# A two-layer encoder on one core: unit loads for the last expert, fewer routing steps, alpha x added earlier, output products in alternating row groups, pool tables laid out by partition

## What was changed

The pieces of the last expert of layer 1 become two loads of two units for gate and single units for up and down (before, only down came in units). The routing does its comparisons in one table of 64 and reduces it in one instruction, and folds the tests for the best group and the chosen experts into the products that follow. All four alpha x sums of layer 0's output move ahead of `project_out(0)` and start the accumulation. The products of `q_cum` with the states alternate between the two heads of a pair, which lie in different halves of the rows. Two fillers get shorter. The pool tables and the pool weights are stored in DRAM as one contiguous run for each partition.

```diff
--- before.py
+++ after.py
@@ -98,8 +98,10 @@
         units = MATRIX_UNITS
         if layer == 0 and matrix < RING // MATRIX_UNITS:
             units = 2
-        elif layer == 0 and matrix < RING // MATRIX_UNITS + 2 or layer == 1 and matrix == TURN_UNITS // MATRIX_UNITS - 1:
+        elif layer == 0 and matrix < RING // MATRIX_UNITS + 2:
             units = 1
+        elif layer == 1 and matrix >= TURN_UNITS // MATRIX_UNITS - 3:
+            units = 2 if matrix == TURN_UNITS // MATRIX_UNITS - 3 else 1
         for first in range(0, MATRIX_UNITS, units):
             yield MATRIX_UNITS * matrix + first, units
 
@@ -209,6 +211,7 @@
             pool[tok, g, tok] -= 1.0
 
     pool = np.concatenate([pool[P * s:P * (s + 1), :, lo:hi] for s, (lo, hi) in enumerate(map(reached, range(NT)))])
+    pool = np.ascontiguousarray(pool.reshape(NT, P, -1).transpose(1, 0, 2)).reshape(P, -1)
     return {"consts": c, "mix_consts": mix, "gla_keep": keep, "bucket_onehot": onehot, "pool_windows": pool}
 
 
@@ -236,6 +239,7 @@
         "w_in_units": np.stack([by_partition(w_in[:, col:col + 256]).reshape(P, UNIT) for col in W_IN_COLS]),
         "w_out_units": np.stack([by_partition(w_out[2 * P * n:2 * P * (n + 1)]).reshape(P, UNIT) for n in range(W_OUT_UNITS)]),
         "gate_rows": rows,
+        "w_pool_unit": np.ascontiguousarray(np.asarray(inputs["w_pool"])[0].reshape(4, 2, P, POOL_W).transpose(2, 0, 1, 3)).reshape(P, UNIT),
         "router_columns": router_columns(inputs["w_router"]),
     }
 
@@ -295,9 +299,10 @@
         mean_var = cut(4).rearrange("p (t s) -> p t s", t=NT)
         ln_rstd = cut(2)
         affinity, select, routed, gates = (cut(32).rearrange("p (t e) -> p t e", t=NT) for _ in range(4))
-        rt32 = [cut(32) for _ in range(3)]
+        rt32 = [cut(32) for _ in range(2)]
+        better = cut(64)
         rt16 = [cut(16) for _ in range(4)]
-        rt8 = [cut(8) for _ in range(8)]
+        rt8 = [cut(8) for _ in range(7)]
 
 
 
@@ -516,8 +521,8 @@
                     sp.dma_start(norm_par[i][:, n, :], A[a][layer, which].partition_broadcast(P)).then_inc(norm_in[i], 16)
 
             load_norm(1)
-            sp.dma_start(pool_m, A["pool_windows"].rearrange("(s p) g t -> p s g t", p=P)).then_inc(landed[SLOT_WINDOWS], 16)
-            sp.dma_start(w_pool, A["w_pool"][0].rearrange("g (k p) n -> p g k n", p=P)).then_inc(landed[SLOT_W_POOL], 16)
+            sp.dma_start(ring[:, SLOT_WINDOWS, 0:scale_at], A["pool_windows"]).then_inc(landed[SLOT_WINDOWS], 16)
+            sp.dma_start(ring[:, SLOT_W_POOL, :], A["w_pool_unit"]).then_inc(landed[SLOT_W_POOL], 16)
             for first, stop, dst in scales:
                 sp.dma_start(dst, A["pool_scale"][0, POOL_W * first:POOL_W * stop].partition_broadcast(P)).then_inc(scale_in, 16)
             load_norm(2)
@@ -583,7 +588,7 @@
             def add_input(t, h):
 
                 pe.wait_ge(x_in[t], 16)
-                mm(acc[t][h][:, :], alpha_ident, x_sb[:, t, HALF * h:HALF * (h + 1)], start=False, stop=False)
+                mm(acc[t][h][:, :], alpha_ident, x_sb[:, t, HALF * h:HALF * (h + 1)], start=True, stop=False)
 
             def mm_split(dst, lhs, rhs, start, stop):
 
@@ -718,19 +723,19 @@
 
             pe.wait_ge(states_ready, 3)
             for t in range(NT):
-                for head in range(GLA_HEADS):
-                    hp, h = divmod(head, 2)
-                    rows = slice(GLA_DK * h, GLA_DK * (h + 1))
+                for hp in range(2):
                     cols = slice(P * (2 * t + hp), P * (2 * t + hp + 1))
-                    o = bank[2 + h]
-                    mm(o[:, cols], masked[:, 2 * t + hp, h, :], gla_v[:, t, GLA_DV * head:GLA_DV * (head + 1)], start=True, stop=False)
-                    inter = [(n, d, c) for n in (2 * t, 2 * t + 1)
-                             for d, c in ((0, n - 1), (1, NCHUNK - 2 - n)) if c >= 0]
+                    for h in range(2):
+                        head = 2 * hp + h
+                        mm(bank[2 + h][:, cols], masked[:, 2 * t + hp, h, :], gla_v[:, t, GLA_DV * head:GLA_DV * (head + 1)], start=True, stop=False)
+                    inter = [(n, d, c) for d in (1, 0) for n in (2 * t, 2 * t + 1) for c in ((n - 1, NCHUNK - 2 - n)[d],) if c >= 0]
                     final = {n: (n, d, c) for n, d, c in inter}
                     for n, d, c in inter:
-                        last = mm(o[CHUNK * (n % 2):CHUNK * (n % 2 + 1), cols],
-                                  q_cum[rows, 2 * d + hp, CHUNK * n:CHUNK * (n + 1)],
-                                  states[rows, 2 * d + hp, c, :], start=False, stop=(n, d, c) == final[n])
+                        for h in range(2):
+                            rows = slice(GLA_DK * h, GLA_DK * (h + 1))
+                            last = mm(bank[2 + h][CHUNK * (n % 2):CHUNK * (n % 2 + 1), cols],
+                                      q_cum[rows, 2 * d + hp, CHUNK * n:CHUNK * (n + 1)],
+                                      states[rows, 2 * d + hp, c, :], start=False, stop=(n, d, c) == final[n])
                 last.then_inc(gla_o_psum, 1)
             project(9)
 
@@ -788,7 +793,7 @@
                             cols = slice(D * kk + HALF * h, D * kk + HALF * (h + 1))
                             last = mm_split(acc[t][h][:, :], [o[:, k, P * t:P * (t + 1)] for o in (xT_r, xT_low_r)],
                                             [slot_r[slot][:, cols] for slot in (high_slot(u), MIX_SLOT[u])],
-                                            k == 0, k == KD - 1)
+                                            False, k == KD - 1)
                     if between and t == 0:
                         between()
                     if n == W_OUT_UNITS - 1:
@@ -812,25 +817,25 @@
             pe.wait_ge(pT_ready, 2)
             transpose_output(0, bank[6])
             diff_values(1)
+            add_input(1, 0)
             diff_scores(3)
+            add_input(1, 1)
+            for h in range(2):
+                add_input(0, h)
             pe.wait_ge(oT_low, 1)
             transpose_output(1, bank[6])
             project_out(0)
             pe.wait_ge(oT_low, 2)
             diff_transpose(2)
-            add_input(0, 0)
             diff_values(2)
             project_out(1)
             pe.wait_ge(diff_out_ready, 1)
             pe.wait_ge(s_ready, NT * DIFF_HEADS)
             transpose_output(2, bank[4])
             diff_transpose(3)
-            add_input(0, 1)
-            add_input(1, 0)
             diff_values(3)
 
             def last_transposes():
-                add_input(1, 1)
                 pe.wait_ge(diff_out_ready, 2)
                 transpose_output(3, bank[5])
 
@@ -946,7 +951,7 @@
                 pe.wait_ge(T_dve, 1 + 3 * layer)
                 partial_logits(1)
                 fold_logits(1).then_inc(logits_psum, 1)
-                keep_busy(bank[6], 22)
+                keep_busy(bank[6], 18)
 
                 pe.wait_ge(routed_ready, layer + 1)
                 mm(bank[5][:, 0:NE], rank_tri, routed[:, 0, :], start=True, stop=True)
@@ -956,7 +961,7 @@
                 mm(bank[6][:, 0:NE], ones, routed[:, 1, :], start=False, stop=True).then_inc(count_psum, 1)
                 first = first_turn * NE + layer
                 gather(first)
-                keep_busy(bank[4], 3)
+                keep_busy(bank[4], 2)
                 transpose_gathered(first)
                 keep_busy(bank[4], 3)
                 more = more_rounds_of(pe, layer)
@@ -1446,12 +1451,11 @@
 
             def count_better(count, values):
 
-                greater, equal = (r.rearrange("p (t a b) -> p t a b", t=NT, a=4) for r in rt32[1:3])
+                greater, equal = (better[:, 32 * w:32 * (w + 1)].rearrange("p (t a b) -> p t a b", t=NT, a=4) for w in range(2))
                 v.tensor_tensor(greater, bc(values, 2, 4), bc(values, 3, 4), ALU.is_gt)
                 step(v.tensor_tensor(equal, bc(values, 2, 4), bc(values, 3, 4), ALU.is_equal))
                 step(v.tensor_tensor(equal, equal, bc(earlier.rearrange("p (a b) -> p a b", a=4), 1, NT), ALU.mult))
-                step(v.tensor_tensor(greater, greater, equal, ALU.add))
-                step(v.tensor_reduce(count, greater, X_AXIS, ALU.add))
+                step(v.tensor_reduce(count, better.rearrange("p (w t a b) -> p t a w b", w=2, t=NT, a=4), mybir.AxisListType.XY, ALU.add))
 
             def route(layer):
 
@@ -1466,22 +1470,25 @@
                 v.tensor_tensor(rt8[0], pair_max[:, :, 0], pair_max[:, :, 1], ALU.add)
                 step(v.tensor_tensor(rt8[1], pair_sum[:, :, 0], pair_sum[:, :, 1], ALU.max))
                 step(v.tensor_tensor(rt8[2], rt8[0], rt8[1], ALU.max))
-                score, count, best_g, sel4, aff4, chosen = (r.rearrange("p (t g) -> p t g", t=NT) for r in rt8[2:8])
+                score, count, best_g, sel4, aff4 = (r.rearrange("p (t g) -> p t g", t=NT) for r in rt8[2:7])
                 top = rt16[2][:, 0:2]
                 count_better(count, score)
```

(17 more changed lines are left out.)

## The program it belongs to

```python
for layer in range(2):
    if layer == 0:
        h = x @ w_in[0]                      # q, k, v, g of the GLA, low-rank gate, q, k, v of the attention
        o_gla = gla_mixer(...)               # 4 heads, key width 64, value width 128, chunks of 64, both directions
        o_diff = diff_mixer(...)             # 4 heads, two softmax maps each, relative-position bias
        mix = concatenate([o_gla, o_diff]) @ w_out_mix[0]
    else:
        mix = pool_mixer(x, w_pool[0], pool_scale[0])   # 4 channel groups, windows 2, 4, 8, 16, minus identity
    x = layer_norm(ALPHA * x + mix, ...)
    ffn = grouped_moe(x, ...)
    x = layer_norm(ALPHA * x + ffn, ...)

def grouped_moe(x, w_router, router_bias, w_gate, w_up, w_down):
    aff = sigmoid(x @ w_router)
    sel = aff + router_bias                              # 16 experts in 4 groups of 4
    group_score = sum(top_k(grouped(sel), 2))            # best group by its two best
    best_group = argmax(group_score)
    idx = top_k(where(in_group, sel, -inf), 2)           # two experts inside it
    w = aff[idx] / sum(aff[idx])
    for e in range(16):
        y += gates[:, e] * ((silu(x @ w_gate[e]) * (x @ w_up[e])) @ w_down[e])
```

## Baseline

| what | number |
|---|---|
| device time, median of 3 runs | 1099.3 us (1099.24 to 1101.78) |
| the profiled execution's own time | 1101.8 us |
| its span, with a mean granted clock of 0.988 | 1099.9 us |
| TensorE busy | 1034.3 us (94%) |
| weights and other data moved | 432.17 MB, mean 393 GB/s |
| moved from 300 to 500 us | 431 GB/s |
| chain that ended last | 70% TensorE, 22% DMA, 5% VectorE |
| L873 (expert products) in the chain, one matrix | 32 instructions, 7.1 us |
| L887 (scatter), 64 rows, 512 columns, its two row groups in turn | 8 instructions, 1.92 us |
| L853 (gather), first of layer 0 and later ones | 2.95 us, 1.72 us |

### Its profile

How to read it: one execution, slowest core, us unless ns; L and a number is a source line. 1 busy time by engine, 2 the same in 40 slices (tenths; PEclk the granted TensorE clock), 3 DMA queues, 4 the chain that set the end, 5 groups by cost and what they waited for, 6 DMA issues and landing times.

```text
span 1099.9 us, 12486 instructions
## 1 busy us (share of the span) xinstructions
PE 1034.3 (94%) x5278; PEld 467.0 (42%) x5278; DVE 258.0 (23%) x557; ACT 149.2 (14%) x271; POOL 6.7 (1%) x17
## 2 busy tenths in 40 slices
PE   6999899999999999999999799999999999999985
PEld 5998674333333333333333653333333333333331
DVE  4665753111111111111111631111111111110114
ACT  6535521000000000000001120000000000000001
POOL 1000000000000000000000000000000000000000
PEclk9999899999999999999999899999999999999998
DMA  9736596999999999999999999999999999999992
GB/s 360 300 116 262 235 374 254 403 436 432 428 432 431 431 430 431 431 433 429 432 429 411 434 431 428 432 433 426 432 436 426 432 433 425 436 430 428 435 414 86
DMA packets 23383, 432.17 MB, mean 393 GB/s; under 512 B 2615, under 2 KB 4039, under 8 KB 7068
## 3 DMA queue, kind: packets, MB, share of 16 engines
q1 hardware_dynamic: 22620, 429.06, 92.0%
q0 software_dynamic: 704, 2.25, 0.5%
HBM read 430.24 MB, written 1.06 MB: 392 GB/s over the span
## 4 chain that ended last, share of the span: by engine, by line
PE 70%; DMA 22%; DVE 5%; issue 1%; ACT 1%; DVEq 0%; another core or an unknown queue 0%; SPq 0%
PE bank L873 45%; DMA ring<-w_gate_dram 22%; PE bank L887 4%; PE bank L573 4%; PE bank L853 4%; PE bank L591 3%; PE bank L593 3%; PE bank L592 3%; PE bank L994 1%; DVE small L1430 1%; PE bank L981 1%; DVE x_sb L1436 1%; PE bank L918 1%; DVE x_sb L1444 0%; DMA ring<-x_T_dram 0%
## 5 line engine op out<-in xcount | busy, mean ns | idle before, releaser
L873 PE MATMUL bank<-ring,arena 128*64 128x512 f32 x2048 | 454.2, 594 | 24.1 <-DMA ring<-w_gate_dram 18.3
L873 PEld LDWEIGHTS bank<-ring,arena 128*64 128x64 f32 x2048 | 146.8, 137 | 322.9 <-issue 312.8
L873 PE MATMUL bank<-ring,xT 128*64 128x512 f32 x1024 | 226.8, 595 | 0.0
L1542 DVE TENSOR_TENSOR xT<-xT,bank 128x512 f32<-128x512 f32 x32 | 22.0, 688 | 478.1 <-PE bank L873 478.1
L873 PEld LDWEIGHTS bank<-ring,xT 128*64 128x64 f32 x1024 | 70.9, 137 | 133.2 <-issue 127.9
L1193 ACT ACTIVATE xT<-bank 128x512 f32<-128x512 f32 x32 | 19.1, 597 | 485.4 <-PE bank L873 485.3
L1548 DVE COPY xT<-bank 128x512 f32<-128x512 f32 x32 | 22.1, 692 | 213.5 <-PE bank L873 213.5
L853 PE MATMUL bank<-x_sb,arena 128*64 128x512 f32 x272 | 65.5, 601 | 1.0 <-DVE arena L1497 1.0
L887 PE MATMUL bank<-xT 64*128 64x512 f32 x256 | 63.6, 615 | 2.1 <-DVE xT L1548 2.1
L1010 ACT ACTIVATE arena<-bank 128x512 f32<-128x512 f32 (+1 forms) x38 | 21.4, 563 | 277.5 <-PE bank L853 273.6
L591 PE MATMUL bank<-slot_r,xT_r 128*128 128x256 f32 (+1 forms) x128 | 41.8, 327 | 0.0
(11 more groups left out here) (184 smaller groups left out, 635.1 us busy)
## 6 DMA issues: line engine op xcount, KB each, us to landing
ring<-w_down_dram SPq DMA_DIRECT2D x29, 4096.0 KB, 37.7
ring<-w_gate_dram SPq DMA_DIRECT2D x29, 4096.0 KB, 35.6
ring<-w_up_dram SPq DMA_DIRECT2D x29, 4096.0 KB, 39.4
ring<-w_in_units_dram SPq DMA_DIRECT2D x12, 1024.0 KB, 13.3
ring<-w_gate_dram SPq DMA_DIRECT2D x4, 2048.0 KB, 8.4
ring<-w_up_dram SPq DMA_DIRECT2D x4, 2048.0 KB, 11.8
ring<-w_down_dram SPq DMA_DIRECT2D x4, 2048.0 KB, 10.8
ring<-w_out_units_dram SPq DMA_DIRECT2D x4, 1024.0 KB, 4.7
```

Source lines behind the costliest of these rows:

```text
L873: last = mm(dst[SLOTS * h:SLOTS * (h + 1), :], lhs[:, k % 4, SLOTS * (k // 4):SLOTS * (k // 4 + 1)], fours(weight, h) if columns else weig ...
L1542: v.tensor_tensor(hidden, silu_g, bank[5][:, :], ALU.mult).then_inc(h_ready, 1)
```

## Forecast, written ahead of the run

Weight transfers and TensorE alternate as limits; an earlier first expert product, within the transfers' 8 to 9 us rest, brings the end forward equally. Terms 3.0 + 2.0 + 1.0 + 1.2 + 5.3 = 12.5 us gave 1087 us, range 1083 to 1092.

## Measured

Run time went down by 0.93%.

The kernel now takes 1090.1 us (median of 4 runs, 1089.3 to 1090.3) against 1099.8 us (1099.2 to 1101.8, 4 runs) before: ratio 0.9907, 95% interval 0.9890 to 0.9924, so 9.7 us by the medians, and clear of the noise. The forecast was 1087 us with a range of 1083 to 1092.

What follows compares the result with a forecast made beforehand.

Steps and rivals of the forecast that it cites:

- GLA output products in alternating row groups: L731's 24 products of 64 rows, alternated, should need some 2/3 of their time ahead of the first expert: 3.0 us less.
- The alpha x sums moved into TensorE's rest: 3.4 us of sums move into TensorE's 2.6 us wait for L1374; gain at most 2.6 us, 2.0 us taken.
- Routing and shorter filler: Layer 0's routing loses three steps of about 0.2 us and one wait, 0.6 us; with the shorter filler 1.0 us.
- The danger that the forecast named: Fewer fillers keep TensorE at half speed through the first expert, up to 26 us longer: 1103 us; slower given 0.02.
- Pool tables by partition: Transfers at 590 to 600 us moved 377 GB/s instead of 431; contiguous runs were to gain 1.2 us.
- Fine pieces for the last expert: Layer 1's end: of 7.1 us of products after the last up landing, units leave 1.8 us; 5.3 us less.

## Looking back

### Why the prediction was right, and which of its terms were mis-sized

The kernel went from 1099.8 to 1090.1 us. The main cause is that TensorE's first expert product begins earlier: 8.1 us in the profiled executions, 6.7 us of it from the change. The transfers of the weights set the pace of layer 0's last experts and of layer 1's, and around that product they had rested for 8 to 9 us (from about 171 to 180 us, with the product at 177.1 us), because the ring was full and its first slots came free only some 3 us behind the product. Whatever brings the product forward brings the transfers' new start forward with it: the time from the product to the last gate matrix of layer 0 was 399.8 us before and 399.6 us after. The rest itself is hardly shorter now (about 163.5 to 171.5 us), since the mixer, whose end lets the ring fill, ends earlier too. The other gains are 3.1 us in the last expert and 0.5 us from the pool tables.

The forecast named this mechanism, and 1087 us with a range of 1083 to 1092 held the time. Its gain, 12.3 us against a before of 1099.3, was too large by a quarter. That it wasn't further off is partly luck: one term was 1.2 us too small and three were 3.4 us too large together. Term by term:

- **GLA output products in alternating row groups, forecast 3.0 us.** Measured: the section shrank from 7.80 to 4.74 us. With the heads one after another again, and everything else as changed, it took 7.80 us. The cause was right. The size was right too, but didn't follow from the step given for it, which was that products of 64 rows alone would shrink to two thirds: of their 4.7 us that is 1.6 us, and even of all 7.8 us it is 2.6 us. In fact these products took half the time in alternation (2.3 us less), and the masked products over all rows, which stand between them, gave another 0.8 us.
- **The alpha x sums moved into TensorE's rest, forecast 2.0 us.** Measured: 3.2 us between the two traces, 3.0 us when the sums alone were put back. The size was too small and the cause was another one. The forecast counted 3.4 us of sums that move into a wait of 2.6 us, so a gain of at most 2.6 us, and left the clock out. But with the sums left in their old places and idle fillers put into the rest, only 0.4 us of the 3.0 us were lost. The rest of 2.6 us, with 0.9 us more of waiting shortly before it, had dropped TensorE's granted clock to 0.52 over the following 6 us; the first twelve products of the output projection took 0.43 us each instead of 0.23, 2.4 us in all, and the four transposes ahead of them 1.11 us instead of 0.46 us. The sums' own time is nearly hidden: without them TensorE waits 2.6 us for VectorE. The chain of the kernel before shows these products at 0.43 us right behind the wait, and the forecast did not use them. Each kernel was profiled once, so how often the clock falls there isn't known. The Trainium skill ("TensorE: Matmul & The Clock Gate", Part 1) has the array's clock at half rate until activity releases it, 1.2 against 2.4 GHz; the traces agree, with 0.52 and 1.00.
- **Routing and shorter filler, forecast 1.0 us.** Measured: 0.5 us from the first layer norm to the first expert product. The routing steps themselves gave 0.64 us (6.14 to 5.50 us from the first step to the gather), as forecast. Behind them the gather took 3.63 us instead of 2.95 us, so at a lower clock on average, and the stretch from the gather to the first expert product, with one filler fewer and back at full clock sooner, 2.29 us instead of 2.82 us; what the fillers give by themselves isn't shown. That a shorter filler ahead of the gather costs clock was not tried by itself, and the traces don't bear it out: in the six other kernels, all with the same short fillers, the gather took 2.52 to 3.64 us, and in all eight, the kernel before among them, the granted clock fell to half within a microsecond of its start. The danger that the forecast named, TensorE at half speed through the whole first expert, did not happen: 0.83 was granted both before and after in the ten microseconds with the gather and the first expert product, and 1.00 in the next ten.
- **Pool tables by partition, forecast 1.2 us.** Measured: 0.5 us between the traces, 0.56 us with the old layout put back alone, by the stretch of the trace that holds these loads (the times of whole runs don't resolve it). The step that failed is the comparison: it set the rate of ten microseconds (377 GB/s) against the mean rate of 431 GB/s, as if the tables were all of the difference. The changed kernel moves 421 GB/s in a window of 20 us there and the old layout 410; the 10 GB/s still missing from the mean belong to something that the new layout leaves as it is; what it is stays open.
- **Fine pieces for the last expert, forecast 5.3 us.** This is the term that was off most: measured 3.1 us between the traces, and 3.4 us by the medians when the old pieces were put back. The forecast took the last up matrix's landing as the limit, with all its 7.1 us of products behind it, of which single units would leave 1.8 us. But before the change TensorE had waited only 2.6 us for the last gate matrix and 0.6 us for up, as it was busy with the expert before until then, and a finer landing can't give back more waiting than there is. After the change TensorE ran through the last expert with no wait at all. With the last two experts in fine pieces TensorE came early enough to wait for landings in the last expert (0.9 us and 0.5 us), and the kernel took 1088.8 us, 1.3 us less (1.1 us by the trace).

The forecast's terms sum to 12.5 us. The traces have 3.1 + 3.2 + 0.5 + 0.5 + 3.1 = 10.4 us for the same five, beside 1.3 us ahead of the change and 0.2 us of unassigned difference; the medians have 9.7 us.

### What to carry to other kernels

Where weights stream through a ring and the transfers set the pace, look for the stretch in which the transfers themselves rest: here time that TensorE saved ahead of its end was worth its full length, while the same shorter routing in layer 1 was hidden behind the transfers. Beside it, time came only from the transfers themselves (0.5 us) and from TensorE's work and waits around the last landings (3.1 us). Before pricing finer pieces by their landings, add up the waits that the consumer really has there; here this sum, 3.2 us, was about what they gave. And where TensorE has a rest of some microseconds just before a dense stretch, look at the granted clock behind it: work put into the rest, even useless work, can be worth more than the work that it takes off the chain.

### What the runs showed that was not expected

- A wait of 2.6 us, with one of 0.9 us that ended about 1 us before it, was followed by about 5 us of full activity at half clock (granted 0.52 before, 0.54 with the sums put back; 1.00 with the rest filled, by the sums or by idle products).
- TensorE's wait of about 2 us for a gate matrix, once per expert, now and then did the same: in the changed kernel the eight instructions behind the last gate matrix of layer 0 took 3.10 us instead of 1.94 us. The transfers hid it.
- The issue of unit loads is not free: in the changed kernel the down units of the last expert occupied the issuing queue for 4 to 10 us each, where the earlier pieces took 0.33 us. They were issued over 32 us ahead of their landing, and TensorE did not wait for them.
